# The last two expert slots of a diffusion layer: rows gathered by halves, filler products on TensorE, and a sum kept in two banks

### What is the reference?

```python
experts = jnp.take_along_axis(cand_idx..., pos, axis=-1)
g = jax.nn.softmax(best, axis=-1).astype(xc.dtype)
u = peer_u[experts]
v = peer_v[experts]
a = jax.nn.gelu(jnp.einsum('thkd,td->thk', u, xc), approximate=False) * g
return jnp.einsum('thk,thkd->td', a, v)
...
x_new = x_mid + gt_f * rmsnorm(peer_ffn(hf, ...), g_ffn_post[layer])
```

### What was edited?

Slots 62 and 63 are both gathered as halves, in the order u of 62, u of 63, v of 62, v of 63. Behind each of slots 55 to 60 TensorE makes three products, and behind slot 61 five, of a 128x128 matrix of ones with half of the token rows into bank 7, which nobody reads. The expert sum is kept in two banks, each with 256 of the 512 columns; the first is squared while TensorE still makes the last products into the second.

```diff
+LAST = 2
+WARM = {s: 3 for s in range(SLOTS - 9, SLOTS - 3)} | {SLOTS - 3: 5}
...
-                if s == SLOTS - 1:
-                    break
+                if s >= SLOTS - LAST:
+                    continue
...
-            pool.wait_ge(idx_last_ready, 2)
-            for n, rows_of in enumerate((rows_in[s % RING], v_last_in)):
-                g.indirect_dma_start(out=ring[at % RING][:, n * D:(n + 1) * D], out_offset=None, in_=halves,
-                                     in_offset=bass.IndirectOffsetOnAxis(ap=idx_last[n][:, :], axis=0),
-                                     ).then_inc(rows_of, 16)
+            pool.wait_ge(idx_last_ready, 2 * LAST)
+            for l in range(LAST):
+                s = SLOTS - LAST + l
+                g.indirect_dma_start(out=ring[(NCH + s) % RING][:, 0:D], out_offset=None, in_=halves,
+                                     in_offset=bass.IndirectOffsetOnAxis(ap=idx_last[l][0][:, :], axis=0),
+                                     ).then_inc(rows_in[s % RING], 16)
+            for l in range(LAST):
+                s = SLOTS - LAST + l
+                g.indirect_dma_start(out=ring[(NCH + s) % RING][:, D:2 * D], out_offset=None, in_=halves,
+                                     in_offset=bass.IndirectOffsetOnAxis(ap=idx_last[l][1][:, :], axis=0),
+                                     ).then_inc(v_last_in[l], 16)
...
-            act.wait_ge(v_used, SLOTS)
-            f(y_sq.rearrange("p k t -> p (k t)"), bank(2), ACT.Square, accum_out=o_ss[:, :]).then_inc(o_sq_ready, 1)
+            for side, done, n in ((0, acc_left, 1), (1, v_used, SLOTS)):
+                act.wait_ge(done, n)
+                w = slice(side * D // 4, (side + 1) * D // 4)
+                f(y_sq.rearrange("p k t -> p (k t)")[:, w], bank(2 + side, D // 4), ACT.Square,
+                  accum_out=o_ss[:, side:side + 1]).then_inc(o_sq_ready, 1)
...
             for s in range(SLOTS):
                 pe.wait_ge(diag_ready, s + 1)
-                if s == SLOTS - 1:
-                    pe.wait_ge(v_last_in, 16)
+                if s >= SLOTS - LAST:
+                    pe.wait_ge(v_last_in[s - SLOTS + LAST], 16)
                 rows = ring[(NCH + s) % RING][:, D:2 * D]
-                for half in range(2):
-                    ins = mm(ps[half * OWN:(half + 1) * OWN, 2, :], diag[s % 4][:, :], rows[:, half * D // 2:(half + 1) * D // 2],
-                             start=(s == 0), stop=(s == SLOTS - 1), tile_position=(0, half * OWN))
+                for side in range(2):
+                    for half in range(2):
+                        at = half * D // 2 + side * D // 4
+                        ins = mm(ps[half * OWN:(half + 1) * OWN, 2 + side, 0:D // 4], diag[s % 4][:, :], rows[:, at:at + D // 4],
+                                 start=(s == 0), stop=(s == SLOTS - 1), tile_position=(0, half * OWN))
+                    if s == SLOTS - 1 and side == 0:
+                        ins.then_inc(acc_left, 1)
                 ins.then_inc(v_used, 1)
+                for _ in range(WARM.get(s, 0)):
+                    mm(bank(7), ones[:, :], hf_tok[:, 0:D // 2], start=True, stop=True)
```

More of the change, by code:

```diff
@@ L182, in build @@
         tok_rs = sb("tok_rs", [P, OWN])
-        o_ss = sb("o_ss", [P, 1])
+        o_ss = sb("o_ss", [P, 2])
         o_std = sb("o_std", [P, 1])
@@ L292, in build @@
         x_mid_tok = y_tok
-        idx_last = [sb(f"idx_last{n}", [P, 1], U32) for n in range(2)]
+        idx_last = [[sb(f"idx_last{s}_{n}", [P, 1], U32) for n in range(2)] for s in range(LAST)]
         gcol_row = sb("gcol_row", [P, D // 2])
@@ L378, in build @@
         logits_ready, gate_exp, idx_ready = sem("logits_ready"), sem("gate_exp"), sem("idx_ready")
-        idx_last_ready, v_last_in = sem("idx_last_ready"), sem("v_last_in")
+        idx_last_ready = sem("idx_last_ready")
+        v_last_in = [sem(f"v_last_in{n}") for n in range(LAST)]
         dot_ready, gelu_ready, diag_ready = sem("dot_ready"), sem("gelu_ready"), sem("diag_ready")
+        acc_left = sem("acc_left")
         o_sq_ready, o_sum_done, o_std_ready, out_ready, out_stored = map(
@@ L634, in _ @@
             f(spare[:, 2:3], col("eps"), ACT.Sqrt)
-            act.wait_ge(v_used, SLOTS)
-            f(y_sq.rearrange("p k t -> p (k t)"), bank(2), ACT.Square, accum_out=o_ss[:, :]).then_inc(o_sq_ready, 1)
+            for side, done, n in ((0, acc_left, 1), (1, v_used, SLOTS)):
[3 more added lines that the diff above has]
+                  accum_out=o_ss[:, side:side + 1]).then_inc(o_sq_ready, 1)
             act.wait_ge(o_sum_done, 1)
-            f(o_std[:, :], bank(3, 1), ACT.Sqrt, scale=1.0 / D, bias=col("eps")).then_inc(o_std_ready, 1)
+            f(o_std[:, :], bank(6, 1), ACT.Sqrt, scale=1.0 / D, bias=col("eps")).then_inc(o_std_ready, 1)
         @block.vector
@@ L935, in _ @@
                         dve.wait_ge(idx_ready, 2 * HG)
-                        for n in range(2):
-                            v.tensor_scalar(idx_last[n][:, :], idx[:, SLOTS - 1:], 2.0, float(n), ALU.mult,
-                                            ALU.add).then_inc(idx_last_ready, 1)
+                        for l in range(LAST):
+                            of = SLOTS - LAST + l
+                            for n in range(2):
+                                v.tensor_scalar(idx_last[l][n][:, :], idx[:, of:of + 1], 2.0, float(n), ALU.mult,
+                                                ALU.add).then_inc(idx_last_ready, 1)
                 expert_dot(s)
@@ L946, in _ @@
             dve.wait_ge(final_rows_ready, 2)
-            dve.wait_ge(o_sq_ready, 1)
-            step.add(v.tensor_tensor(gcol_row[:, :], bank(2), gcol_row[:, :], ALU.mult))
+            for side in range(2):
+                dve.wait_ge(o_sq_ready, side + 1)
+                w = slice(side * D // 4, (side + 1) * D // 4)
+                step.add(v.tensor_tensor(gcol_row[:, w], bank(2 + side, D // 4), gcol_row[:, w], ALU.mult))
             dve.wait_ge(o_std_ready, 1)
@@ L1254, in _ @@
             pe.wait_ge(o_sq_ready, 1)
-            mm(bank(3, 1), fold[:, :], o_ss[:, :], start=True, stop=True).then_inc(o_sum_done, 1)
+            mm(bank(6, 1), fold[:, :], o_ss[:, 0:1], start=True, stop=False)
+            pe.wait_ge(o_sq_ready, 2)
+            mm(bank(6, 1), fold[:, :], o_ss[:, 1:2], start=False, stop=True).then_inc(o_sum_done, 1)
 def _order(core):
```

### What does the profiler show before the change?

How to read it: one execution, slowest core, us unless ns; L and a number is a source line. 1 busy time by engine, 2 the same in 40 slices (tenths; PEclk the granted TensorE clock), 3 DMA queues, 4 the chain that set the end, 5 groups by cost and what they waited for, 6 DMA issues and landing times.

```text
span 398.7 us, 4462 instructions; the slowest of 8 cores (393.7 to 398.7 us)
## 1 busy us (share of the span) xinstructions
PE 251.7 (63%) x1691; PEld 134.3 (34%) x1691; DVE 223.7 (56%) x544; ACT 71.0 (18%) x178; POOL 99.5 (25%) x88
## 2 busy tenths in 40 slices
PE   3987789569899760696054572645635565656844
PEld 1665577246668760584011110101001000101600
DVE  0334235855637629294699548964489454444454
ACT  3421233022401020023122001200012000000102
POOL 0000004940010000028221632265422544433000
PEclk9998899689899895799565855676555855555776
DMA  7999999999979999999999999999999999999991
GB/s 222 313 329 322 341 332 328 339 328 310 321 219 321 336 346 337 339 339 331 335 306 334 335 343 339 341 334 337 338 330 339 321 339 335 335 332 339 333 309 45
DMA packets 18745, 127.08 MB, mean 319 GB/s; under 512 B 2338, under 2 KB 2850, under 8 KB 4260
## 3 DMA queue, kind: packets, MB, share of 16 engines
q0 software_dynamic: 9360, 67.11, 50.0%
q1 hardware_dynamic: 8784, 59.25, 45.1%
q10 hardware_dynamic: 580, 0.44, 0.4%
HBM read 126.53 MB, written 0.26 MB: 318 GB/s over the span
## 4 chain that ended last, share of the span: by engine, by line
DMA 52%; PE 22%; DVE 18%; issue 5%; POOL 1%; ACT 1%; SPq 1%; DVEq 0%; POOLq 0%
DMA ring<-in_experts,idx 33%; DMA ring<-in_ada_rows 7%; DMA ring<-in_ada_mix 7%; PE ps L1240 5%; PE ps L1060 4%; DMA ring<-in_w_out 4%; DVE ring L710 4%; PE ps L1008 3%; PE ps L962 2%; PE ps L1137 2%; DVE ring L911 1%; POOL ring L477 1%; PE ps L1150 1%; PE ps L1142 1%; PE ps L990 1%
## 5 line engine op out<-in xcount | busy, mean ns | idle before, releaser
L1240 PE MATMUL ps<-ring,diag 128*64 128x512 f32 x256 | 106.0, 946 | 95.9 <-DVE diag L919 95.9
L911 DVE SCALAR_TENSOR_TENSOR ring<-ring,hf_tok 128x1024 f32<-128x1024 f32 x64 | 78.4, 1226 | 68.4 <-DMA ring<-in_experts,idx 68.3
L477 POOL DMA_INDIRECT ring<-in_experts,idx x63 | 73.0, 1158 | 170.2 <-PE ps L1240 97.0
L1240 PEld LDWEIGHTS ps<-ring,diag 128*64 128x64 f32 x256 | 19.6, 189 | 179.0 <-DVE diag L919 173.8
L710 DVE SCALAR_TENSOR_TENSOR ring<-ring,silu_row 128x1024 f32<-128x1024 f32 x32 | 39.9, 1290 | 16.7 <-DMA ring<-in_ada_rows 16.7
L628 ACT ACTIVATE gel<-dot 128x1 f32<-128x1 f32 x64 | 13.0, 203 | 156.1 <-DVE ring L911 156.1
L919 DVE TENSOR_SCALAR diag<-fold,gel,gate 128x64 f32<-128x64 f32 x64 | 21.6, 337 | 1.4 <-ACT gel L628 1.4
L1060 PE MATMUL ps<-ring,hfd 128*64 128x128 f32 x256 | 16.1, 288 | 8.0 <-DVE hfd L846 8.0
L1008 PE MATMUL ps<-w_kva,x_t 128*128 128x192 f32 x96 | 18.5, 345 | 1.9 <-DVE w_kva L685 1.9
L1060 PE MATMUL ps<-ring,h_own 128*64 128x128 f32 x288 | 18.7, 289 | 0.0
L1008 PEld LDWEIGHTS ps<-w_kva,x_t 128*128 128x128 f32 x96 | 16.5, 201 | 4.7 <-issue 3.4
(11 more groups left out here) (213 smaller groups left out, 316.5 us busy)
## 6 DMA issues: line engine op xcount, KB each, us to landing
ring<-in_ada_rows SPq DMA_DIRECT2D x16, 1024.0 KB, 20.3
ring<-in_ada_mix SPq DMA_DIRECT2D x8, 1024.0 KB, 24.2
ring<-in_w_gate SPq DMA_DIRECT2D x8, 1024.0 KB, 27.0
ring<-in_wq SPq DMA_DIRECT2D x8, 1024.0 KB, 26.3
ring<-in_w_poolx SPq DMA_DIRECT2D x4, 1024.0 KB, 8.2
ring<-in_w_out SPq DMA_DIRECT2D x4, 1024.0 KB, 15.5
x_t<-in_x_t SPq DMA_DIRECT2D x4, 768.0 KB, 20.0
ring<-in_uq SPq DMA_DIRECT2D x2, 768.0 KB, 35.1
```

The source lines that it names most:

```text
L477: g.indirect_dma_start(out=ring[at % RING][:, :], out_offset=None, in_=a["experts"], in_offset=bass.IndirectOffsetOnAxis(ap=idx[:, s:s + 1 ...
L911: v.scalar_tensor_tensor(out=u, in0=u, scalar=1.0, in1=hf_tok[:, :], op0=ALU.mult, op1=ALU.mult, accum_out=dot[:, s:s + 1]).then_inc(dot_r ...
L1240: ins = mm(ps[half * OWN:(half + 1) * OWN, 2, :], diag[s % 4][:, :], rows[:, half * D // 2:(half + 1) * D // 2], start=(s == 0), stop=(s = ...
```

### How fast was the old version?

| | |
|---|---|
| Time, median of 3 executions | 398.3 us (398.01 to 401.53) |
| The profiled execution: own time, span of its slowest core | 400.4 us, 398.7 us |
| Spans of the 8 cores | 393.7 to 398.7 us |
| Mean granted TensorE clock of the slowest core, share of full speed | 0.737 |
| Busy: TensorE products, VectorE, ScalarE, GpSimd | 63%, 56%, 18%, 25% |
| DMA over the span | 319 GB/s mean |
| 378 to 390 us: products busy, granted clock, DMA busy share | 6.27 us, 0.72, 0.88 |
| 390 to 399 us: products busy, granted clock, DMA busy share | 4.01 us, 0.69, 0.09 |

### Did it help?

Change in run time: +2.7%.

The changed kernel takes 410.18 us (median of 6, 409.0 to 410.65) against 398.21 us before (median of 6, 397.9 to 401.53). The ratio is 1.0266, with a 95% interval of 1.0229 to 1.0302: slower by 2.7%. Some executions of a kernel run slower, with a lower clock on some cores, whatever the kernel; the ratios and intervals of this document leave these out, so a ratio is not always the quotient of the two medians. In the profiled execution (410.65 us) the spans of the cores are 403.2 to 407.8 us.

A forecast was written before the change was run, and what follows sets the result against it. Gathers bound the old closing stretch; with fillers, TensorE's in-order queue would: 20.8 + 8.7 = 29.5 us from 373.7, ending near 403.2 instead of 393.82. Less 0.4 us of tail, about 9 us longer: 407.0 us, range 402.5 to 411.0.

The forecast's parts named there:

- TensorE's queue of fillers: After the final rows, 23 filler products at 0.90 us each in TensorE's in-order queue: 20.8 us.
- A turn longer than the arrival of a slot: In the closing slots, three fillers and a slot take 3.7 us, more than the 3.1 to 3.5 us between slots.
- The sum: TensorE from the end of the final rows: 23 x 0.90 plus nine slots at 0.97, together 29.5 us, ending near 403.2.
- the shorter tail: After the last expert product, the closing part gives back 0.4 us.
- the stretch before: In the unchanged kernel, TensorE free of the final rows about 373.7 us, its last products ending at 393.82.
- the higher clock: Products of the last two slots: with a raised clock about 1.9 us instead of 3.66.
- the earlier last weight: Reordered gathers bring slot 62's u ahead of its v, so the last weight comes perhaps 0.8 us sooner.
- the split square: At the close, squaring the expert sum in two parts saves about 0.3 us.
- The strongest way to the other side: Should a filler take half as long, fillers fit TensorE's idle gaps; end near 396.5 us; 0.10 for faster by over 1%.
- the sum of 19.1 us: TensorE's closing queue should a filler take half as long: 8.7 us of slots plus 10.4 us of fillers.

### Why was the prediction right?

407.0 us with 402.5 to 411.0 was forecast, slower with a chance of 0.77; 410.18 us was measured, near the upper end of the range. The mechanism was right: TensorE's queue of fillers, and not the transfers, sets the end. The size came out short.

**The main cause is the fillers' own time in TensorE's in-order queue.** Taken out, they leave the changed kernel at 398.66 us, 0.998 of the kernel before (0.9957 to 1.0004); put alone into the kernel before, they make it 1.0249 of itself (1.0176 to 1.0322), which answers for the 1.0266 of the whole change within the interval. And it is their length, not their number: the same 23 at half the width give 1.0009 (0.9972 to 1.0046).

**A turn longer than the arrival of a slot.** The forecast was 3.7 us for three fillers and a slot against 3.1 to 3.5 us between slots. The turn measured 3.78 us (2.77 + 1.01); the dots started 2.8 to 3.4 us apart in this stretch of the changed kernel (2.5 to 3.7 before). As TensorE came late out of the final rows, it never caught up: the last expert weight was made at 389.43 us, but the product of the slot ahead of it began only at 401.30 us.

**The sum.** 23 x 0.90 plus 9 x 0.97 was 29.5 us from the end of the final rows. Measured were 29.95 us on every core: six turns of 2.77 and one of 4.49 make 21.1 us of fillers, the rest is slots. Costs taken from products elsewhere in the same trace (six products of 128x512 in 5.42 us, two slots in 1.94 us) held to within 2%.

**The size of the whole was short by some 3 us.** The forecast let the stretch grow from 20.1 us (373.7 to 393.82) to 29.5 us and, less the shorter tail, added 9 us to the median. The term that was most mis-sized is the stretch before: its start was put at 373.7 us, but the final rows of that core went on to 374.3, as the row of their last two instructions (L1250) in the timeline of before shows:

```profile
373.94 0.38 PE L1250 MATMUL ps<-gcol_diag,ones 128*64 128x128 f32 x2
```

So the stretch was 19.46 us on that core, and 19.6 us in the mean of the eight. It grew by 10.4 us, less the shorter tail by 10.1. The ratio of 1.0266 on 398.21 us is 10.6 us (9.1 to 12.0 by its interval), and the medians differ by 12.0. The profiled execution of before was also 2 us slower (400.4 us) than the median to which the 9 us were added. What the difference between 10.1 and 12.0 us is made of, the runs do not show.

**The shorter tail came in nearly as forecast.** From the end of the last expert product to the end of the slowest core's span 4.87 us stood before and 4.60 after, 0.27 us less; 0.4 had been put down. It is too small to be seen beside the rest.

**The gathers by halves and the higher clock are worth about what was forecast, but the fillers hid it.** The forecast gave the earlier last weight, the higher clock and the split square some 2.5 us by themselves (0.8, 1.8 and 0.3 us, which add up to 2.9). In the changed kernel none of it counts, because the last products wait for fillers. Without the fillers the last dot runs ahead of the data, the product of slot 62 waits for its v instead of its weight (388.05 us on the slowest core), and the products of both slots follow at about half the clock, in 3.70 us there against 3.69 before. Counted from the landing of the last gather, the last product then ends at 2.80 us in the mean of the cores, against 3.42 before: 0.6 us gained, if the landing itself is taken as given. With one filler behind each of seven slots the clock stays high and it ends at 1.64 us, 1.2 us sooner still. With some 0.3 us of tail that makes about 2.1 us. The measured times agree but show it weakly: 0.998 without fillers is not told apart from 1, and 0.9952 (0.9918 to 0.9986) with seven is a gain of 0.6 to 3.3 us. The runs did not try the halved gathers and the split sum each by itself.

**The strongest way to the other side failed on its condition.** This was that a filler takes half as long, and it gave 396.5 us. The fillers took their full time; where they were given half the width, the sum of 19.1 us became 20.1, TensorE never waited in it, and the time was that of the kernel before (1.0009), not better.

### What carries over to other kernels?

Work that only keeps an engine's clock up stands in that engine's in-order queue like any other, so its time counts against the gap that it is to fill: multiply the length of a filler by its number in a turn, add the real work, and compare with the interval at which the real inputs arrive. Here three fillers made a 3.78 us turn and lost 2.7%, while one made a turn of about 2 us, held the clock at 1.00 and gave a ratio of 0.9952 to the kernel before. The turn alone is not enough: with fillers half as wide it was 2.50 us against some 3.2 us between slots, and still the engine never waited and nothing was gained: it began the stretch with one or two slots piled up, and the last two slots stood behind five fillers in a row. So add up the whole queue from where it starts, and compare its end with the landing of the last input. Read the price of a product from another place in the same trace where it ran at the same clock, and read the start of a stretch from the last instruction ahead of it. Where transfers of different cores end microseconds apart, measure a small gain from the landing of the last one.

### What did the runs show of the hardware that was not expected?

When TensorE's queue set the pace, eight cores with different transfer times took the same stretch to 0.01 us (29.95 us, and 20.14 us for half the width). A stretch that agrees so closely across cores is here a sign that no memory transfer is part of it; the stretches that waited for gathers spread by 1.5 to 2.4 us.

Twice as many products of half the width for each slot raised the busy time of weight loads for the experts from 19.6 to 45.6 us over the kernel, without lengthening a slot: four instructions of 512 columns and eight of 256 both took 1.01 us at full clock and 1.97 us at half (367.33 us before, 366.58 us after, granted clock 0.50).

TensorE does not start all products in the order of the program. In the trace of the changed kernel a product of slot 55 started at 372.70 us, ahead of three instructions of the final rows (372.80 to 373.02) that stand before it in the program; the same happened before the change (373.73 against 373.83 to 374.05), and on all eight cores of both. In both cases the two write different halves of PSUM's partitions.
